# Decay and rate low-rank products as two 64-row tiles, side by side, in a hybrid decoder step

## What was changed

The decay product moves from behind the key projection to the rate product's place, after the back's transposes and products. Both are now matmuls over 64 rows, the decay product over rows 0 to 63 and the rate product over rows 64 to 127, written one right after the other, each into its bank as before. Both waits for a free bank and the wait for the staged weights come before the pair, with a wait for a semaphore that has been set since the start (`settle`). Nothing changes on the other engines.

```diff
@@ -636,9 +636,6 @@
                 project(pe, i, U_RK, 0)
             if front:
                 project(pe, i, U_RK, 1)
-                done(pe, "stage_lora", i)
-                bank_free(pe, i, U_W)
-                mm(pe, pj[1][:, 0:T], wst["w"][:], lwa[:], True, True).then_inc(sem("projected"), 1)
             if back:
 
                 past(pe, "abkr_ready", n)
@@ -665,8 +662,12 @@
                 last.then_inc(sem("prod"), 1)
                 meanwhile(0)
             if front:
+                done(pe, "stage_lora", i)
+                bank_free(pe, i, U_W)
                 bank_free(pe, i, U_A)
-                mm(pe, pj[0][:, 0:T], wst["a"][:], lwa[:], True, True).then_inc(sem("projected"), 1)
+                settle(pe)
+                mm(pe, pj[1][:, 0:T], wst["w"][0:LORA, :], lwa[0:LORA, :], True, True).then_inc(sem("projected"), 1)
+                mm(pe, pj[0][:, 0:T], wst["a"][LORA:P, :], lwa[LORA:P, :], True, True).then_inc(sem("projected"), 1)
                 project(pe, i, U_R, 0)
                 project(pe, i, U_R, 1)
             if back:
```

## The computation

```python
r_, k_, v_, w_lo, a_lo, g_lo = jnp.split(sh, SHIFT_SPLITS, axis=-1)
w_log = -jax.nn.softplus(-(p['rwkv_w0'] + jnp.tanh(w_lo) @ p['rwkv_w2'])) - 0.5
decay = jnp.exp(-jnp.exp(w_log))
a = jax.nn.sigmoid(p['rwkv_a0'] + a_lo @ p['rwkv_a2'])
```

## Where the time went without the edit

| what | value |
|---|---|
| time, median of 3 (lowest to highest) | 792.84 us (791.26 to 793.02) |
| profiled execution, its own time | 792.34 us |
| its span | 790.8 us |
| mean granted TensorE clock | 0.966 |
| PE busy | 715.1 us (90%) |
| PEld busy | 507.4 us (64%) |
| DVE busy | 387.8 us (49%) |
| ACT busy | 183.8 us (23%) |
| POOL busy | 105.6 us (13%) |
| DMA, mean rate | 225 GB/s |

### Its profile

One profiled execution on the slowest core, in us unless ns is written; L12 is line 12 of the kernel. 1 busy time (PEld: TensorE's weight loads), 2 busy tenths in 40 slices (PEclk: granted clock), 3 DMA queues, 4 the chain that ended last, 5 costly groups with the idle time before them and its releaser, 6 DMA issues. The chain is left out here.

```text
span 790.8 us, 18035 instructions
## 1 busy us (share of the span) xinstructions
PE 715.1 (90%) x7135; PEld 507.4 (64%) x7135; DVE 387.8 (49%) x992; ACT 183.8 (23%) x451; POOL 105.6 (13%) x112
## 2 busy tenths in 40 slices
PE   2779999999999999999999999996899998696884
PEld 1567877877877777778778776456765653453431
DVE  3124565676576585585675665562413333122224
ACT  3122331331332423413313313031011000000004
POOL 0010041041041041131320411310000000000000
PEclk9989999999999999999999999996899999998988
DMA  9933653844834736635547437936589999999992
GB/s 247 267 105 107 185 129 94 220 108 124 217 93 134 189 86 169 157 106 154 141 108 196 128 120 243 408 96 245 234 341 417 419 417 419 421 416 420 419 401 90
DMA packets 113371, 177.71 MB, mean 225 GB/s; under 512 B 8202, under 2 KB 93540, under 8 KB 100525
## 3 DMA queue, kind: packets, MB, share of 16 engines
q1 hardware_dynamic: 108220, 166.50, 62.8%
q0 software_dynamic: 2944, 9.18, 4.1%
q10 hardware_dynamic: 2160, 1.39, 0.8%
HBM read 168.68 MB, written 8.36 MB: 224 GB/s over the span
## 5 line engine op out<-in xcount | busy, mean ns | idle before, releaser
L315 PE MATMUL banks<-xt,wall 128*128 128x264 f32 (+1 forms) x1024 | 257.4, 399 | 7.2 <-PEq L148 6.4
L315 PEld LDWEIGHTS banks<-xt,wall 128*128 128x128 f32 x1024 | 189.6, 191 | 49.5 <-issue 9.6
L1770 PE MATMUL banks<-ring,xg 128*32 128x256 f32 x1024 | 66.9, 407 | 19.8 <-DMA ring<-in_expert_w_gate_dram 17.9
L1770 PEld LDWEIGHTS banks<-ring,xg 128*32 128x32 f32 x1024 | 38.4, 117 | 49.4 <-issue 34.1
L1742 PE MATMUL banks<-G,xn 128*128 128x128 f32 x384 | 45.8, 280 | 0.0
L1742 PEld LDWEIGHTS banks<-G,xn 128*128 128x128 f32 x384 | 44.5, 195 | 0.1
L1806 PE MATMUL banks<-ysb,SW 128*128 128x512 f32 (+1 forms) x84 | 39.9, 610 | 0.0
L1793 PE MATMUL banks<-ring,hT 128*32 128x512 f32 x256 | 29.3, 595 | 6.2 <-ACT hT L1867 6.2
L315 PE MATMUL banks<-wall,merged 128*128 128x512 f32 (+1 forms) x128 | 34.3, 494 | 0.5 <-DVE merged L1015 0.5
L315 PE MATMUL banks<-xt,wlast 128*128 128x264 f32 x128 | 33.9, 398 | 0.0
L1987 DVE TENSOR_TENSOR x<-x,banks 128x512 f32<-128x512 f32 (+1 forms) x42 | 28.7, 684 | 9.4 <-PE banks L1806 9.4
(11 more groups left out here) (393 smaller groups left out, 1155.1 us busy)
## 6 DMA issues: line engine op xcount, KB each, us to landing
wall<-in_w_in_dram SPq DMA_DIRECT2D x64, 512.0 KB, 4.0
ring<-in_expert_w_gate_dram SPq DMA_DIRECT2D x32, 1024.0 KB, 25.1
ring<-in_expert_w_up_dram SPq DMA_DIRECT2D x32, 1024.0 KB, 26.2
ring<-in_expert_w_down_dram SPq DMA_DIRECT2D x28, 1024.0 KB, 26.5
vbc<-scr_rows SPq DMA_DIRECT2D x16, 640.0 KB, 7.2
wlast<-in_w_in_dram SPq DMA_DIRECT2D x8, 512.0 KB, 4.1
room<-in_state_ret_dram SPq DMA_DIRECT2D x8, 512.0 KB, 5.2
out_ret_s_dram<-room POOLq DMA_DIRECT2D x8, 512.0 KB, 4.0
```

Of the source, the lines that this page charges most:

```text
L315: return nc.tensor.matmul(out, lhsT, rhs, start=start, stop=stop, skip_group_check=loose)
L1770: last = mm((GB, UB)[m][quad(i), 0:DE], xg[q % 2][:, kk, quad(i)], place(stage * QE + i)[:, kk * DE:(kk + 1) * DE], start=(kk == 0), stop= ...
```

## On the chip

Change in run time: +0.41%.

| what | before | after |
|---|---|---|
| time, median of 11 (lowest to highest) | 790.67 us (789.91 to 793.02) | 794.74 us (793.01 to 796.31) |
| ratio | | 1.0041, 95% interval 1.0031 to 1.0052 |
| span of the profiled execution | 790.8 us | 793.0 us |
| PE busy | 715.1 us | 711.9 us |
| PEld busy | 507.4 us | 503.5 us |

The kernel became 0.41% slower by the ratio, which is 3.2 us; the two medians lie 4.1 us apart, at the upper end of the interval. Yet TensorE is busy for 3.2 us less. The median of before is lower here than the 792.84 us of its first three runs, because eleven are taken.

A forecast was written before the change was run, and what follows sets the result against it. The prediction took TensorE to bound the kernel during the mixer passes. Seven times 0.35 plus 0.8 us made 3.2 us later, from 792.8 to 796.0 us, with a range of 793.0 to 798.6 us.

The forecast's parts named there:

- TensorE bounds the passes: In the mixer passes TensorE is busy for all 55.00 us of a middle pass, so chain changes are paid in eight passes.
- the wait cancels whatever the overlap gives: Before the receptance projection: it waits for the decay product's tanh, losing 0.2 to 0.5 us a pass, tiles overlapping or not.
- the 0.2 to 0.44 us that were forecast: At the pair of 64-row products: if the tiles overlap, this much less TensorE work a pass.
- The size of the loss a pass: Receptance projection starts at 262.8 to 263.1 instead of 262.60: 0.2 to 0.5 us lost a pass.
- The forecast chain: Product starts at 261.62, ends 0.61 us later, tanh takes 0.48 us, signals and weight load 0.1 to 0.3 us, then projection.
- The forecast's upper end: Latest forecast start of the receptance projection in a middle pass: 263.1 instead of 262.60, 0.5 us lost.
- The first pass: Both products wait for `kx` until 49.83, and the tanh behind them costs about 0.8 us more.
- The sum: Over the mixer passes: seven times 0.35 plus 0.8 us is 3.2 us later.
- the expert phase passes the delay on: The phase starts with the mixer's end; its chain through transfers was expected to pass on nearly all the delay.
- the strongest way to not slower: Wait costs no more than overlap gives, or last phase's transfers absorb delay: 792.8 us; within 0.2% had chance 0.22.

## Review

### Why the prediction was right

**The main cause.** The change is 0.41% slower because it puts a tanh on TensorE's path. The decay product shares a PSUM bank with the receptance projection that comes two uses later. Before, the decay product stood 2.7 us ahead of the rate product, and its tanh on ScalarE was over long before the projection; now it stands directly ahead, and in each of the eight passes TensorE idles for 0.54 to 0.57 us until the 0.48 us tanh has read the bank. A steady pass grew from 55.89 to 56.28 us. With the decay product in another bank, place and tiles as in the change, the wait is gone: a pass took 55.64 us and the kernel 790.7 us, ratio to before 1.0001 (0.9988 to 1.0014). That kernel also lets ScalarE's token copies go first and waits for the tanh later; with the same edits and whole 128-row products a pass took 55.89 us, as before, so these edits are not what takes the loss away.

**That TensorE bounds the passes** was right. It was busy for all 55 us of a middle pass, and nearly all of the delay of its chain came out at the end: 3.08 us over the mixer's passes, 2.72 us at the end of the span, both counted from the first projection, against 3.2 us by the ratio (0.41% of 790.67 us).

**That the wait cancels whatever the overlap gives** was right, and shown. The tiles do overlap fully (starts 0.01 us apart). With both products moved in the same way but left as whole 128-row matmuls, in series, a pass took the same 56.28 us and the kernel 794.22 us, ratio 1.0039 (1.0027 to 1.0052). With the wait taken away in both forms, tiles gave 55.64 us a pass and whole rows 55.89: the overlap is worth 0.25 us, the lower end of the 0.2 to 0.44 us that were forecast, but only where nothing waits behind it. Put the other way, the wait costs 0.39 us a pass with whole rows and 0.64 us with tiles, and the difference is the overlap.

**The size of the loss a pass** was forecast as 0.2 to 0.5 us, with 0.35 in the sum, and is 0.39 us. The forecast chain was met almost step by step: counted from the key projection's start the pair began 5.90 us later, where 5.91 us were forecast, the product took 0.71 us instead of 0.61 us, the tanh 0.48 us, and the signals around it 0.09 us, where 0.1 to 0.3 us were allowed for signals and weight load. The forecast's upper end was added up 0.1 us too high: the terms give 263.0 and not 263.1, hence 0.4 us. So 0.29 us of the loss lie between the key projection and the receptance projection (7.18 us against 6.89 us). The other 0.1 us lies behind the projection's start and was not in the forecast: its first weight load is no longer hidden behind the matmul before it, and the step to the next work takes 3.87 instead of 3.76 us.

**The first pass** was forecast to lose 0.8 us more at the wait for `kx`. From the first projection to the first mark it lost 0.56 us (46.37 against 45.81 us), but its start, up to the last part of `kx`, happened to be 0.29 us shorter in that trace (7.23 against 7.52 us). `kx` and the receptance projection of the first pass, before (first fence) and after (second), start us, us, engine:

```profile
49.55 0.22 DVE L1056 SCALAR_TENSOR_TENSOR kx<-banks,pt,mshift 128x8 f32<-128x8 f32 x1
...
50.38 7.50 PE L315 MATMUL banks<-xt,wall 128*128 128x272 f32 x32
```

```profile
48.74 0.22 DVE L1057 SCALAR_TENSOR_TENSOR kx<-banks,pt,mshift 128x8 f32<-128x8 f32 x1
...
50.31 7.60 PE L315 MATMUL banks<-xt,wall 128*128 128x272 f32 x32 [0.54 <-ACT thw L912]
```

From there to the receptance projection it takes 1.57 us instead of 0.83 us, 0.74 us more, and to the first mark 0.85 us more: the forecast term was right.

**The sum** of seven times 0.35 us and 0.8 us came to 3.2 us, and 3.08 us were measured in the passes and 3.2 us by the ratio. That it fits so closely is in part luck: a steady pass lost a little more, and the third pass (0.18 us) and the start of the first one less. The predicted 796.0 us lies 1.3 us above the measured 794.74 us, because it was added to the median of three runs of before, which was 2.2 us above the later one.

**That the expert phase passes the delay on** was right: its first transfer on the chain of waits starts at 638.95 instead of 636.37 us, 2.58 us later, and the span ends 2.2 us later (the traced execution began its first projection 0.5 us earlier than the one of before). So the strongest way to not slower, transfers that take up the delay or an overlap worth as much as the wait, did not happen.

**What was missed** is the price of the 64-row form. The prediction's sum has no term for it. With the tiles alone, each product at its old place, a pass took 56.43 us, longer than the change's, and the kernel 795.56 us, ratio 1.0056 (1.0043 to 1.0069). That ratio does not stand clear of the change's 1.0041 (1.0031 to 1.0052), and in its trace 1.28 us are an idle stretch in the second pass; but the 0.54 us that two separate 64-row products add to a steady pass are plain. The forecast of the change came out right without this term because there the wait hides the cost as it hides the overlap. That is luck too.

**What stays open**: TensorE's idle stretches without a releaser in the second and third pass (1.44 and 0.58 us with the tiles and an own bank, 0.30 us with whole rows there, 1.28 us with the tiles at their old places), and why whole rows with an own bank measured 1.0023 (1.0008 to 1.0037) with a steady pass equal to before's. Set against the 1.0039 of whole rows behind the wait, that is 1.3 us, where seven times 0.39 us would be 2.7 us: for whole rows the steady pass shows what the wait costs, and the time of the kernel only in part.

### What to carry to other kernels

When a product moves closer to the next writer of its PSUM bank, look first for the engine that reads the bank in between: overlap won just ahead of such a wait is worth nothing. The wait goes when the product gets another bank or other matmuls are put between (here 55.64 and 55.90 us a pass against 56.28), but only the first of the two also kept the overlap's gain: before the change a pass took 55.89 us. Count what a 64-row tile costs between 128-row work (here 0.54 us a pass for two that stood apart). That it pays to put small-K matmuls next to others of their own shape follows from this, but was not tried here. And where runs scatter more than the effect, compare the distance of one recurring instruction in the steady loop, which repeats here within 0.02 us, and look at the first passes by themselves.

### What the runs showed of the hardware that was not expected

- Two matmuls on rows 0 to 63 and 64 to 127, written one after the other in the source and each made of two instructions, run interleaved: the first halves start at 262.61 and 262.62 us, the second at 262.94 and 262.95. Whether the compiler or the engine puts them in this order no run shows. The Trainium skill, TensorEngine Tiling (Array Packing), Key Properties, says that different tiles can load and multiply in parallel; the trace agrees.
- The pair takes more than half of two whole products: from its start to the next projection 0.64 us pass, where two whole products take 1.00 us (261.45 to 262.45), and the projection's own step then takes 0.11 us more (3.87 against 3.76 us). What remains is the 0.25 us a pass.
- A wait for another engine right ahead of a group of matmuls costs TensorE more than the idle time. With whole 128-row products behind the wait the projection's weight load and first matmul start together (263.71 and 263.72 us), and the next work follows 3.86 us later; without the wait the load starts 0.22 us ahead (262.23 and 262.45 us) and it is 3.76 us.
- A single 64-row product between 128-row work costs more than a whole one: 0.64 us to the next 128-row instruction against 0.44 us.
